# A hybrid decoder layer on one core: six prompt blocks for five, a third accumulation mix, the chunk inverse by I - P, a shorter ranking

## The chip, the core and the metric

The kernel runs as one program on one core of a Trainium2 chip. Time is device time in microseconds (us) of one execution. TensorE is PE in the profile (its weight loads are PEld), VectorE is DVE, ScalarE is ACT, GpSimd is POOL, and SyncE (SP) issues most of the direct DMAs. All data are 32-bit floats; PE leaves two records for one such matmul.

## What is computed

1024 prompt tokens and 8 x 4 sample tokens go through one layer: a combined projection, sliding-window attention and an RWKV-7 recurrence side by side, gates, an output projection, and then a PEER layer, which picks for every token and each of 8 heads 16 of 16384 experts and needs each expert's two rows (u and v, 1024 numbers each):

```python
h = rms_norm(x, g1); proj = h @ w_in + b_in                     # q, k, v, RWKV columns, gates
att = window_attn(q, k, v)                                      # window 128, sinks
S = S * w - (S @ kk) (kk * a)^T + v k^T; y = S @ r              # per token and head
x = x + (gate_a * (att @ w_up_a) + gate_b * (rw @ w_up_b)) @ w_o
s = (rms_norm(x, g2) @ w_query) against sub_keys                # 8 heads x 2 halves x 128 keys
idx, gate = top 16 of the 16 x 16 best pairs, softmax           # per token and head
x = x + sum_k gate_k * gelu(u[idx_k] . h2) * v[idx_k]
```

A prompt state S starts from zero, a sample's from the given state. Weight matrices that the tokens share are 68 pieces of 128 x 1024 numbers (524 KB each), the expert rows 8 KB for each token, head and choice.

## The kernel before

Two streams of work share the five engines. The **front** does the dense layer for one block of tokens after another. `BLOCK_TILES` says how many tiles of 128 tokens a block has, (1, 2, 2, 2, 1); the last block also has the 32 sample tokens, and two stages of its own (`datt`, decode attention, and `dec`, the sample recurrence). A block goes through `norm`, `proj`, `att`, `el`, `ch`, `out`, `merge`, `op`, `qy`, and loads all 68 weight pieces again, four at a time in `weights_in`. Six fences a block let the stages share memory: at a fence every engine waits for the other four.

The **experts** run in 528 slots. A unit is one head of one tile (66 units, the samples in the last two), a slot two of its 16 choices. For each choice POOL fetches 128 rows of 8 KB by an indirect DMA into `ring` (ten buffers, L2077), DVE forms the dot product with the token (L2203: two records each, so four records a slot), ACT makes the weight (gelu, times the gate), and the v half is added up either by PE, with a diagonal matrix that ACT builds (L2272, L2304), or by DVE (`accumulate`, L2102). Ahead of that DVE ranks each unit's scores in five steps (`keys_first` to `ids_second`). A tile's experts can start when its block has left `qy`, so block 0 runs with no experts beside it, and the last tile's experts with no front.

Each engine has one program. `interleave` writes it from both streams: the table `FETCHED` says at which slot a block's front shall have come to its `qy`, `SHARES` splits the slots between two entries over the stages, and a front step is written behind the slot that the resulting `pace` gives. `MIXES` says by stage which of eight rows in turn PE and which DVE accumulates; `owner` reads it.

The recurrence runs in chunks of 64 tokens, two a tile. A chunk inverts a triangular matrix per head by five levels (`NL`); a level on one half of the heads was, on PE, ACT, PE, DVE in turn:

```python
z = mm(b_p[h][...], self.alv[...], x_of(l), ...)                      # PE: P = A X
e.copy(self.Pm[h][:], bank[3 * h][:, 0:2, :])                         # ACT L1383
mm(bank[1 + h][...], y_of(l), p_, ...); z = mm(..., p_, y_of(l), ...) # PE
e.tensor_tensor(self.XY[h][:, part, :], self.XY[h][:, part, :],
                bank[1 + h][:, part, :], ALU.subtract)                # DVE L1724
```

Of the kernel before, what the change touches and what calls it, by code (L numbers as in the profile page):

```python
# [7 lines left out]
ALU = mybir.AluOpType  # L8
# [5 lines left out]
P = 128  # L14
# [21 lines left out]
NL = LEVELS - 1  # L36
PH, NKEY, TOPK = 8, 128, 16
# [5 lines left out]

BLOCK_TILES = (1, 2, 2, 2, 1)
NBK = len(BLOCK_TILES)
# [9 lines left out]
AHEAD = 8  # L55
# [64 lines left out]
HEAD_QY = 23  # L120
FETCHED = (0, 48, 172, 298, 430)

# [73 lines left out]
RANKED = rankings()  # L196
# [9 lines left out]
def late(s):  # L206
# [55 lines left out]
class Program:  # L262
# [64 lines left out]
    def signals(self):  # L327
# [60 lines left out]
            "hrow_in", "x2_in", "found", "keys_used", "idx_by")  # L388
        self.exp_by, self.gate_by, self.dots_by, self.xa, self.wt_by = self.sems(
            "exp_by", "gate_by", "dots_by", "xa", "wt_by")  # L390
        self.diag_by, self.pe_acc, self.dve_acc, self.gf_in, self.sh_in = self.sems(
            "diag_by", "pe_acc", "dve_acc", "gf_in", "sh_in")
        self.tile_done, self.x2_by, self.ss_by, self.root_by, self.inv_by = self.sems(
            "tile_done", "x2_by", "ss_by", "root_by", "inv_by")
        self.y_by2, self.y_out = self.sems(
            "y_by2", "y_out")
        self.sc_in = self.sems("sc_in0", "sc_in1")
# [822 lines left out]
    def front_act(self, e):  # L1220
# [5 lines left out]
        for q in range(NBK):  # L1226
# [140 lines left out]
            for c in range(prompt(q) // CH):  # L1367
# [11 lines left out]
                for n in range(NL):  # L1379
                    yield A + 9 + 4 * n  # L1380
# [123 lines left out]
    def front_dve(self, e):  # L1504
# [13 lines left out]
        for q in range(NBK):  # L1518
# [168 lines left out]
            for c in range(prompt(q) // CH):  # L1687
# [13 lines left out]
                for h in range(2):  # L1701
# [10 lines left out]
                                ).then_inc(self.c_masked, 1)  # L1712
                for n in range(NL):
                    if n + 1 < NL:
                        yield A + 9 + 4 * n
                        level_mask(C, n + 1)
                    yield A + 11 + 4 * n
                    for h in range(2):
                        e.wait_ge(self.c_xy[h], NL * C + n + 1)
                        e.wait_ge(self.c_masked, 4 * (C + 1))  # L1720
                        if n:
                            e.wait_ge(self.c_xyby[h], NL * C + n)
                        part = slice(0 if n + 1 < NL else 2, 4)
# [383 lines left out]
    def experts_dve(self, e):  # L2107
# [3 lines left out]
        def keys_first(u):  # L2111
            z = u % 2
            e.wait_ge(self.sc_in[z], 16 * (u // 2 + 1))
            e.sem_inc(self.passed, 1)
            for half in range(2):
                ch(e.max(out=sv[:, half, 0:8], in_=sc[:, z, half, :]))
            ch.settle()
            e.sem_inc(self.passed, 1)
            for half in range(2):
                ch(e.max_index(out=si[:, half, 0:8], in_max=sv[:, half, 0:8], in_values=sc[:, z, half, :]))  # L2120
                n = ch(e.match_replace(out=sm[:, half, :], in_to_replace=sv[:, half, 0:8], in_values=sc[:, z, half, :],
                                       imm_value=-3.0e38))
            ch.settle()
            e.sem_inc(self.keys_used, 1)

        def keys_second(u):
# [6 lines left out]
            for half in range(2):  # L2133
                ch(e.max_index(out=si[:, half, 8:16], in_max=sv[:, half, 8:16], in_values=sm[:, half, :]))
            ch(e.tensor_tensor(self.cand[:].rearrange("p (a b) -> p a b", a=TOPK),
                               sv[:, 0, :].unsqueeze(2).to_broadcast([P, TOPK, TOPK]),
                               sv[:, 1, :].unsqueeze(1).to_broadcast([P, TOPK, TOPK]), ALU.add))
# [19 lines left out]
        def ids_first(u):  # L2157
# [5 lines left out]
            ch.settle()  # L2163
            for half in range(2):
                ch(e.tensor_tensor(self.hot[:, half],
                                   self.ranksf[:, half, :].unsqueeze(2).to_broadcast([P, TOPK, TOPK]),
                                   self.iota[:].unsqueeze(1).to_broadcast([P, TOPK, TOPK]), ALU.is_equal))
# [17 lines left out]
        for s in range(NSLOT + 2):  # L2185
# [3 lines left out]
            if s < NSLOT:  # L2189
                if j == 0:  # L2190
                    e.wait_ge(self.exp_by, u + 1)
                    y = u % AHEAD
                    e.reciprocal(self.den[:, y, :], self.den[:, y, :]).then_inc(self.gate_by, 1)
                    e.wait_ge(self.gate_by, 2 * u + 1)
                    e.tensor_scalar(self.gate[:, z, :], self.ex[:, y, :], self.den[:, y, :], None, ALU.mult
                                    ).then_inc(self.gate_by, 1)
                    if u % PH == 0:
# [40 lines left out]
    def experts_act(self, e):  # L2238
        ch = Chain(e, self.xa)

        def exps(u):
            y = u % AHEAD
            e.wait_ge(self.idx_by, u + 1)
            e.activation(self.ex[:, y, :], self.bs[:], ACT.Exp, bias=self.nmax[:], accum_out=self.den[:, y, :]
                         ).then_inc(self.exp_by, 1)

        yield 0.0
        exps(0)
        for s in range(1, NSLOT + 2):
# [24 lines left out]
            if s == NSLOT + 1 or (s - 1) % (PH * SLOTS) == 0 and 1 < s <= TILES * PH * SLOTS + 1:  # L2274
# [169 lines left out]
```

## Time and profile before

| | us |
|---|---|
| median of three runs | 4100.89 (4096.45 to 4111.73) |
| profiled execution, its own time | 4104.47 |
| its span, first to last instruction | 4102.6 |
| busy: PE / DVE / ACT / POOL | 3199.2 (78%) / 2894.5 (71%) / 1476.5 (36%) / 1511.7 (37%) |
| moved by DMA | 1379.87 MB, 336 GB/s over the span |
| of it the rows of the experts | 1107.36 MB |

No engine is busy throughout, so the table alone names no bound. It is read by stage, in stretches cut where PE begins a block's stage. A row of such a view has the stretch, its length, the busy time of the engines with their records, the clock that TensorE was granted as a share of full speed, the busy share of the 16 DMA engines and what they moved in GB/s. Restricted to the line of the dot products, its record count over four is the number of slots that the experts advanced in that stretch.

### The profile page before, as it was taken

The numbers are of one execution on the slowest core, as the hardware profiler recorded it, in microseconds if no ns is written. First come the engines' busy times: TensorE is split into PE (matmuls) and PEld (weight loads), VectorE is DVE, ScalarE is ACT, GpSimd is POOL, SyncE is SP. The second block draws the span as 40 slices with busy tenths as digits, with TensorE's granted clock in tenths as the row PEclk, the third lists the DMA queues.
The fourth block names the chain that finished last, engine by engine and source line by source line (L and its number), as shares of the span: only waits on it lengthen the run. The fifth ranks groups of instructions, "written<-read, shape, count | busy, mean of one in ns | idle before, by whom it ended". The sixth has DMA issues, their size and how long they took to land.

```text
span 4102.6 us, 43359 instructions
## 1 busy us (share of the span) xinstructions
PE 3199.2 (78%) x13269; PEld 2126.9 (52%) x13269; DVE 2894.5 (71%) x5996; ACT 1476.5 (36%) x3912; POOL 1511.7 (37%) x1346
## 2 busy tenths in 40 slices
PE   6877879986977889877977889868668778776676
PEld 5755557754644667455535666546235446342221
DVE  2413668645887899767887889678668787587676
ACT  3212443322454235323452345324442235233232
POOL 0100153112336643232356633324355453334343
PEclk8888989998988999999888999979779879989888
DMA  4167745778997899999988899999979899999998
GB/s 150 40 245 289 252 180 203 276 293 345 385 372 298 329 364 410 404 380 376 397 335 322 338 370 421 394 384 411 364 268 364 344 354 401 395 420 420 412 421 325
DMA packets 262970, 1379.87 MB, mean 336 GB/s; under 512 B 33913, under 2 KB 70521, under 8 KB 126402
## 3 DMA queue, kind: packets, MB, share of 16 engines
q0 software_dynamic: 152064, 1107.36, 67.2%
q1 hardware_dynamic: 110674, 269.74, 17.8%
q8 instruction: 106, 1.74, 0.2%
q14 instruction: 126, 1.03, 0.1%
HBM read 1345.31 MB, written 32.70 MB: 336 GB/s over the span
## 4 chain that ended last, share of the span: by engine, by line
PE 35%; DMA 25%; DVE 16%; issue 9%; POOL 5%; ACT 3%; SPq 1%; DVEq 0%; POOLq 0%; ACTq 0%
DMA ring<-in_uv_dram,expert_id 16%; PE acc L2304 11%; DMA weights_in<-in_w_all_dram 5%; PE front L811 5%; PE front L1067 5%; DVE ring L2203 5%; PE front L1122 3%; DVE y_dve L2102 3%; POOL ring L2077 2%; PE front L1085 2%; DMA score_rows<-score_out 2%; PE front L792 1%; PE front L993 1%; DMA s_unit<-score_rows 1%; PE front L1003 1%
## 5 line engine op out<-in xcount | busy, mean ns | idle before, releaser
L2077 POOL DMA_INDIRECT ring<-in_uv_dram,expert_id x1056 | 1231.3, 1166 | 2421.8 <-PE acc L2304 1511.0
L2304 PE MATMUL acc<-ring,diag 128*128 128x512 f32 (+1 forms) x2616 | 1351.7, 657 | 277.4 <-ACT diag L2272 183.9
L2203 DVE CUSTOM_DVE_ANT_0 ring<-ring,h_tile 128x1024 f32<-128x1024 f32 x1056 | 1301.6, 1250 | 353.5 <-DMA ring<-in_uv_dram,expert_id 282.5
L2304 PEld LDWEIGHTS acc<-ring,diag 128*128 128x128 f32 (+1 forms) x2616 | 511.3, 206 | 881.3 <-issue 507.2
L2102 DVE SCALAR_TENSOR_TENSOR y_dve<-ring,weights,y_dve 128x1024 f32<-128x1024 f32 x393 | 516.5, 1314 | 57.9 <-ACT weights L2260 50.1
L2256 ACT ACTIVATE acts<-dots 128x2 f32<-128x2 f32 x528 | 107.3, 203 | 915.8 <-DVE dots L2203 849.1
L811 PE MATMUL front<-hT,weights_in 128*128 128x257 f32 (+6 forms) x1600 | 311.5, 352 | 27.1 <-DVE hT L1529 22.7
L1122 PE MATMUL front<-h2T,weights_in 128*128 128x256 f32 (+2 forms) x1280 | 263.9, 364 | 69.0 <-DMA weights_in<-in_w_all_dram 68.3
L811 PEld LDWEIGHTS front<-hT,weights_in 128*128 128x128 f32 (+2 forms) x1600 | 267.8, 192 | 82.9 <-DVE hT L1529 25.9
L1122 PEld LDWEIGHTS front<-h2T,weights_in 128*128 128x128 f32 x1280 | 229.7, 209 | 112.5 <-issue 91.6
L2272 ACT ACTIVATE diag<-ident,weights 128x128 f32<-128x128 f32 x629 | 235.0, 391 | 89.6 <-PE acc L2304 65.6
L2260 ACT ACTIVATE weights<-acts,gate 128x1 f32<-128x1 f32 x1056 | 254.1, 288 | 17.4
L1067 PE MATMUL front<-hT_again,weights_in 128*128 128x256 f32 (+2 forms) x1280 | 239.8, 344 | 5.2 <-DMA weights_in<-in_w_all_dram 3.8
L1067 PEld LDWEIGHTS front<-hT_again,weights_in 128*128 128x128 f32 x1280 | 212.4, 192 | 36.4 <-issue 11.8
L2256 ACT ACT_TABLE_LOAD x143 | 183.5, 1283 | 4.7 <-DVE dots L2203 2.2
L1085 PE MATMUL front<-weights_in,big 128*128 128x512 f32 (+1 forms) x288 | 144.5, 656 | 51.0 <-DMA weights_in<-in_w_all_dram 34.6
L993 PE MATMUL front<-ch_xy,ch_alv 128*128 128x128 f32 x640 | 102.4, 299 | 53.3 <-DVE ch_brk L1710 32.0
L1383 ACT COPY ch_p<-front 128x256 f32<-128x256 f32 x160 | 59.4, 372 | 229.8 <-PE front L993 228.0
L993 PEld LDWEIGHTS front<-ch_xy,ch_alv 128*128 128x128 f32 x640 | 86.8, 199 | 88.0 <-issue 76.1
L1724 DVE TENSOR_TENSOR ch_xy<-ch_xy,front 128x512 f32<-128x512 f32 (+1 forms) x160 | 96.9, 628 | 44.0 <-PE front L1003 43.6
L1085 PEld LDWEIGHTS front<-weights_in,big 128*128 128x128 f32 (+1 forms) x288 | 55.9, 201 | 137.1 <-issue 79.3
L1003 PE MATMUL front<-ch_xy,ch_p 128*128 128x128 f32 x640 | 119.8, 281 | 0.1
(347 smaller groups left out, 4164.3 us busy)
## 6 DMA issues: line engine op xcount, KB each, us to landing
weights_in<-in_w_all_dram SPq DMA_DIRECT2D x340, 512.0 KB, 8.2
ring<-in_uv_dram,expert_id POOLq DMA_INDIRECT x1056, 11.7
s_unit<-score_rows SPq DMA_DIRECT2D x66, 128.0 KB, 10.2
score_rows<-score_out SPq DMA_DIRECT2D x64, 128.0 KB, 9.4
sub_keys<-in_sub_keys_dram SPq DMA_DIRECT2D x5, 1024.0 KB, 18.9
h_tile<-in_final_g_dram SPq DMA_DIRECT2D x9, 512.0 KB, 8.7
x_rows<-in_x_dram SPq DMA_DIRECT2D x8, 512.0 KB, 13.5
x_rows<-x_rows SPq DMA_DIRECT2D x8, 512.0 KB, 7.1
```

Of the source, the lines that this page charges most:

```text
L811: z = mm(fb[0:rows, m % 4, lo:1 + N], w[:, k, 0:rows], self.hT[:, k, lo:1 + N], start=(k == 0), stop=(k == KT - 1))
L993: z = mm(b_p[h][:, l % 2, :], self.alv[:, (NL * C + n) % 2, l, :], x_of(l), start=True, stop=True)
L1067: z = mm(fb[:, s % FB, 0:N], w[:, at + k, :], of[:, k, 0:N], start=(k == 0), stop=(k == count - 1))
L1085: z = mm(fb[0:n, 2 * tl + d, :], merged[:, k, tl * P:tl * P + n], w[:, d * 512:(d + 1) * 512], start=(k == 0), stop=(k == KT - 1))
L1122: z = mm(fb[:, hc % 2, 0:N], w[:, k, :], self.h2T[:, k, 0:N], start=(k == 0), stop=(k == KT - 1))
L2077: e.indirect_dma_start(out=self.ring[:, kk % RING, :], out_offset=None, in_=self.i["uv"], in_offset=bass.IndirectOffsetOnAxis(ap=self.idx[ ...
L2102: e.scalar_tensor_tensor(out=self.ya[:], in0=v, scalar=w, in1=self.ya[:], op0=ALU.mult, op1=ALU.add).then_inc(self.dve_acc, 1)
L2203: n = e.tensor_tensor_reduce(part, part, self.hrow[:, m % 2, :], 1.0, 0.0, ALU.mult, ALU.add, self.dot[:, z, k:k + 1])
L2256: ch(e.activation(self.act[:, z, ks], self.dot[:, z, ks], ACT.Gelu))
L2260: e.mul(self.wt[:, z, k:k + 1], self.act[:, z, k:k + 1], self.gate[:, z, k:k + 1]).then_inc(self.wt_by, 1)
L2272: e.mul(self.diag[:, (n - 1) % 4, 0:w], places[:], self.wt[:, z, k:k + 1]).then_inc(self.diag_by, 1)
L2304: z = e.matmul(self.acc[0:n, d, :], self.diag[:, (at - 1) % 4, 0:n], self.ring[:, kk % RING, D + d * 512:D + (d + 1) * 512], start=first, ...
```

## The change

Four things are changed together.

1. `BLOCK_TILES` is (1, 1, 2, 2, 1, 1): the first block of two tiles becomes one of one tile, the last of two tiles too, and there are six blocks. All 68 pieces are loaded once more. `FETCHED` is new to match.
2. `owner` has a third kind of mix, `GROWING`: between two entries of `FETCHED` where the front's block is larger than the block whose experts run, DVE accumulates seven of eight rows, whatever the stage. That holds for slots 50 to 109.
3. A level of the inverse has P replaced by I - P: DVE forms it as it leaves PSUM (128x256), and the new X and Y, which PE now gives whole, are copied by ACT (128x512). The engines' turns are PE, DVE, PE, ACT.
4. The ranking: ACT takes over the cast of the indices, the negated maximum and the product of exponentials and reciprocal, and two compares on DVE become one of double size. Two semaphores (`si_by`, `sif_by`) order the cast.

```diff
-BLOCK_TILES = (1, 2, 2, 2, 1)
+BLOCK_TILES = (1, 1, 2, 2, 1, 1)
-FETCHED = (0, 48, 172, 298, 430)
+FETCHED = (0, 50, 110, 232, 358, 430)
+GROWING = "dve dve dve dve dve pe dve dve"
 def owner(kk):
+    if any(FETCHED[q - 1] <= kk // 2 < FETCHED[q] and BLOCK_TILES[q - 1] < BLOCK_TILES[q] for q in range(1, NBK)):
+        return GROWING.split()[k % 8]
 # ACT, a level of the inverse
-                        e.wait_ge(self.c_p[h], NL * C + n + 1)
-                        e.copy(self.Pm[h][:], bank[3 * h][:, 0:2, :]).then_inc(self.c_pby[h], 1)
+                        e.wait_ge(self.c_xy[h], NL * C + n + 1)
+                        e.copy(self.XY[h][:, part, :], bank[1 + h][:, part, :]).then_inc(self.c_xyby[h], 1)
 # DVE, a level of the inverse
-                        e.tensor_tensor(self.XY[h][:, part, :], self.XY[h][:, part, :], bank[1 + h][:, part, :],
-                                        ALU.subtract).then_inc(self.c_xyby[h], 1)
+                        e.tensor_tensor(self.Pm[h][:], two(self.ident[:], 2), bank[3 * h][:, 0:2, :], ALU.subtract
+                                        ).then_inc(self.c_pby[h], 1)
 # DVE, ranking and gate
-            ch(e.tensor_copy(self.sif[:], si[:]))
-            ch(e.tensor_scalar(self.nmax[:], self.bs[:, 0:1], -1.0, None, ALU.mult))
-                    e.tensor_scalar(self.gate[:, z, :], self.ex[:, y, :], self.den[:, y, :], None, ALU.mult
 # ACT, ranking and gate
+            e.copy(self.sif[:], self.si[:]).then_inc(self.sif_by, 1)
+            ch(e.mul(self.nmax[:], self.bs[:, 0:1], -1.0))
+                    ch(e.mul(self.gate[:, z, :], self.ex[:, u % AHEAD, :], self.den[:, u % AHEAD, :]))
```

What the tables give, in slots beside each part of the front (`norm` with `proj`, `att` with `el` and `datt`, `ch`, `dec`, `out` with `merge`, `op` with `qy`), worked out from `FETCHED` and `SHARES`:

| block (tiles) | norm, proj | att, el | ch | dec | out, merge | op, qy | all |
|---|---|---|---|---|---|---|---|
| before 1 (2) | 7 | 10 | 15 | - | 8 | 16 | 56 |
| before 2 (2) | 19 | 24 | 39 | - | 19 | 24 | 125 |
| before 3 (2) | 18 | 25 | 39 | - | 20 | 28 | 130 |
| before 4 (1 and samples) | 15 | 26 | 27 | 23 | 15 | 29 | 135 |
| after 1 (1) | 8 | 10 | 14 | - | 7 | 9 | 48 |
| after 2 (2) | 9 | 12 | 20 | - | 10 | 17 | 68 |
| after 3 (2) | 18 | 24 | 38 | - | 19 | 31 | 130 |
| after 4 (1) | 20 | 23 | 33 | - | 18 | 18 | 112 |
| after 5 (1 and samples) | 9 | 15 | 15 | 13 | 9 | 25 | 86 |

Ahead of the first row stand 3 slots before and 5 after (the rest of block 0's `qy`), behind the last 79 in both. DVE accumulates 402 of the 1056 rows before and 457 after; of the 120 rows of slots 50 to 109 it has 39 before and 101 after.

ACT in the first chunk of block 0 (names that begin with `ch_` are the chunk's buffers, `front` is PSUM, `xN` a count of like instructions), before:

```order
L1378 COPY ch_kT<-front 128x512
L1378 COPY ch_vT<-front 128x512
L1383 COPY ch_p<-front 128x256 x10
L1388 COPY ch_r<-front 128x512
L1390 COPY ch_apt<-front 128x512
```

and after:

```order
L1381 COPY ch_kT<-front 128x512
L1381 COPY ch_vT<-front 128x512
L1387 COPY ch_xy<-front 128x512 x8
L1387 COPY ch_xy<-front 128x256 x2
L1392 COPY ch_r<-front 128x512
```

ACT keeps ten copies a chunk; eight of them are now twice as wide.

DVE in a chunk of the first block of two tiles (L2203 and `ISA` are dot products of the experts, L2102 DVE's own accumulations, `ch_alv` the level masks), before:

```order
L2203 ISA dots 128x1
L1724 TENSOR_TENSOR ch_xy<-ch_xy,front 128x512 x2
L2203 ISA ring,dots<-ring,h_tile 128x1024
L2203 ISA dots 128x1
L1684 TENSOR_TENSOR ch_alv<-ch_araw,level_masks 128x512
L2102 SCALAR_TENSOR_TENSOR y_dve<-ring,weights,y_dve 128x1024
L1724 TENSOR_TENSOR ch_xy<-ch_xy,front 128x512 x2
L1684 TENSOR_TENSOR ch_alv<-ch_araw,level_masks 128x512
L1724 TENSOR_TENSOR ch_xy<-ch_xy,front 128x512 x2
L2203 ISA ring,dots<-ring,h_tile 128x1024
```

and after:

```order
L2203 ISA dots 128x1
L1721 TENSOR_TENSOR ch_p<-ident,front 128x256 x2
L1688 TENSOR_TENSOR ch_alv<-ch_araw,level_masks 128x512
L2102 SCALAR_TENSOR_TENSOR y_dve<-ring,weights,y_dve 128x1024 x2
L1721 TENSOR_TENSOR ch_p<-ident,front 128x256 x2
L1688 TENSOR_TENSOR ch_alv<-ch_araw,level_masks 128x512
L2203 ISA ring,dots<-ring,h_tile 128x1024
L2203 ISA dots 128x1
L2203 ISA ring,dots<-ring,h_tile 128x1024
L2203 ISA dots 128x1
L1721 TENSOR_TENSOR ch_p<-ident,front 128x256 x2
```

Between two levels DVE now has two dot products or two accumulations, where it had one of either; its own step of a level is half as wide and stands ahead of the mask.

## Rows read from the trace of the kernel before

**Rows 1.** Windows, dot products only, block 1: stretch, length, DVE busy (records), clock, DMA

```profile
362.60:460.40 97.80, 15.51 (x25) 0.97 0.73 259
460.40:571.90 111.50, 26.12 (x44) 0.76 0.59 217
571.90:734.10 162.20, 40.28 (x59) 0.99 0.54 195
734.10:845.30 111.20, 18.66 (x33) 0.97 0.74 267
845.30:1018.50 173.20, 40.95 (x69) 0.87 0.88 345
```

**Rows 2.** Windows, all instructions: PE, PEld, DVE, ACT, POOL; block 1's ch, then out, merge

```profile
571.90:734.10 162.20, 150.12 (x1029) 124.66 (x1030) 123.75 (x217) 50.46 (x140) 56.93 (x54) 0.99 0.54 195
734.10:845.30 111.20, 102.17 (x429) 83.23 (x428) 63.70 (x132) 40.85 (x70) 16.78 (x16) 0.97 0.74 267
```

**Rows 3.** Windows, dot products only: block 2, block 3, the stretch behind the front

```profile
1018.50:1883.50 865.00, 309.06 (x498) 0.90 0.91 365
1883.50:2766.20 882.70, 319.97 (x520) 0.89 0.93 372
...
3663.00:4102.60 439.60, 200.26 (x328) 0.87 0.97 397
```

**Rows 4.** Windows, all instructions, block 0: norm and proj; att, el; ch; out, merge

```profile
16.00:63.80 47.80, 43.34 (x348) 42.28 (x348) 12.06 (x38) 14.50 (x38) 0.00 (x0) 0.96 0.68 222
63.80:116.40 52.60, 24.59 (x97) 18.37 (x97) 16.81 (x26) 22.77 (x51) 16.81 (x24) 0.60 0.09 28
116.40:184.90 68.50, 63.15 (x481) 58.03 (x481) 29.75 (x50) 17.09 (x38) 5.97 (x8) 0.96 0.00 1
184.90:237.50 52.60, 48.44 (x400) 47.44 (x400) 14.09 (x33) 9.75 (x20) 0.00 (x0) 0.94 0.74 245
```

**Rows 5.** Windows, dot products only, block 4: proj; att, datt, el; ch; dec; out, merge; op, qy

```profile
2766.20:2876.20 110.00, 36.14 (x60) 0.93 0.99 401
2876.20:3073.20 197.00, 70.19 (x112) 0.79 0.84 319
3073.20:3226.10 152.90, 68.00 (x108) 0.90 0.92 372
3226.10:3386.70 160.60, 55.55 (x84) 0.78 0.84 328
3386.70:3481.30 94.60, 32.65 (x55) 1.00 0.99 400
3481.30:3663.00 181.70, 64.78 (x107) 0.90 1.00 406
```

**Rows 6.** The same view, datt of block 4 alone

```profile
2971.40:3023.10 51.70, 16.61 (x28) 0.83 0.75 276
```

**Rows 7.** Groups by line and shape, whole span: busy us, mean ns of one

```profile
L2304 PE MATMUL acc<-ring,diag 128*128 128x512 f32 (+1 forms) x2616 | 1351.7, 657 | 277.4 <-ACT diag L2272 183.9 <-SPq L566 69.6 <-DVE x L2227 11.5
L2102 DVE SCALAR_TENSOR_TENSOR y_dve<-ring,weights,y_dve 128x1024 f32<-128x1024 f32 x393 | 516.5, 1314 | 57.9 <-ACT weights L2260 50.1 <-SPq L566 6.0 <-DVE att_sx L1593 0.2
...
L1724 DVE TENSOR_TENSOR ch_xy<-ch_xy,front 128x512 f32<-128x512 f32 x128 | 84.6, 682 | 39.6 <-PE front L1003 39.2
...
L1724 DVE TENSOR_TENSOR ch_xy<-ch_xy,front 128x256 f32<-128x256 f32 x32 | 12.3, 413 | 4.4 <-PE front L1003 4.4
...
L1383 ACT COPY ch_p<-front 128x256 f32<-128x256 f32 x160 | 59.4, 372 | 229.8 <-PE front L993 228.0
...
L1390 ACT COPY ch_apt<-front 128x512 f32<-128x512 f32 x16 | 9.4, 585 | 14.5 <-PE front L1013 14.5
...
L2195 DVE TENSOR_SCALAR gate<-exp_s,gate_den 128x16 f32<-128x16 f32 x66 | 17.3, 262 | 2.3
```

**Rows 8.** Groups of POOL's operand builds, block 0's ch and block 3's ch

```profile
L1937 POOL TENSOR_TENSOR ch_ab<-big,headones 128x256 f32<-128x256 f32 x2 | 1.4, 727 | 9.8 <-PE front L982 9.8
...
L1937 POOL TENSOR_TENSOR ch_kb<-big,headones 128x256 f32<-128x256 f32 x6 | 10.1, 1707 | 0.0
```

More of the change, by code:

```diff
@@ L388, in signals @@
             "hrow_in", "x2_in", "found", "keys_used", "idx_by")
[L389 to L396, printed above, removed]
+        self.exp_by, self.gate_by, self.si_by, self.sif_by, self.dots_by = self.sems(
+            "exp_by", "gate_by", "si_by", "sif_by", "dots_by")
+        self.xa, self.wt_by, self.diag_by, self.pe_acc, self.dve_acc = self.sems(
+            "xa", "wt_by", "diag_by", "pe_acc", "dve_acc")
+        self.gf_in, self.sh_in, self.tile_done, self.x2_by, self.ss_by = self.sems(
+            "gf_in", "sh_in", "tile_done", "x2_by", "ss_by")
+        self.root_by, self.inv_by, self.y_by2, self.y_out = self.sems(
+            "root_by", "inv_by", "y_by2", "y_out")
         self.sc_in = self.sems("sc_in0", "sc_in1")
@@ L1379, in front_act @@
                 for n in range(NL):
-                    yield A + 9 + 4 * n
+                    yield A + 11 + 4 * n
                     for h in range(2):
-                        e.wait_ge(self.c_p[h], NL * C + n + 1)
-                        e.copy(self.Pm[h][:], bank[3 * h][:, 0:2, :]).then_inc(self.c_pby[h], 1)
+                        e.wait_ge(self.c_xy[h], NL * C + n + 1)
+                        part = slice(0 if n + 1 < NL else 2, 4)
+                        e.copy(self.XY[h][:, part, :], bank[1 + h][:, part, :]).then_inc(self.c_xyby[h], 1)
                 yield A + 29
@@ L1713, in front_dve @@
                 for n in range(NL):
+                    yield A + 9 + 4 * n
+                    for h in range(2):
+                        e.wait_ge(self.c_p[h], NL * C + n + 1)
+                        e.tensor_tensor(self.Pm[h][:], two(self.ident[:], 2), bank[3 * h][:, 0:2, :], ALU.subtract
+                                        ).then_inc(self.c_pby[h], 1)
                     if n + 1 < NL:
-                        yield A + 9 + 4 * n
+                        yield A + 10 + 4 * n
                         level_mask(C, n + 1)
[L1717 to L1723, printed above, removed]
-                        e.tensor_tensor(self.XY[h][:, part, :], self.XY[h][:, part, :], bank[1 + h][:, part, :],
-                                        ALU.subtract).then_inc(self.c_xyby[h], 1)
                 yield A + 37
@@ L2118, in keys_first @@
             e.sem_inc(self.passed, 1)
+            if u:
+                e.wait_ge(self.sif_by, u)
             for half in range(2):
@@ L2134, in keys_second @@
                 ch(e.max_index(out=si[:, half, 8:16], in_max=sv[:, half, 8:16], in_values=sm[:, half, :]))
+            ch.settle()
+            e.sem_inc(self.si_by, 1)
             ch(e.tensor_tensor(self.cand[:].rearrange("p (a b) -> p a b", a=TOPK),
@@ L2163, in ids_first @@
             ch.settle()
[L2164 to L2167, printed above, removed]
+            ch(e.tensor_tensor(self.hot[:].rearrange("p a k r -> p (a k) r"),
+                               self.ranksf[:].rearrange("p a k -> p (a k)").unsqueeze(2)
+                               .to_broadcast([P, 2 * TOPK, TOPK]),
+                               self.iota[:].unsqueeze(1).to_broadcast([P, 2 * TOPK, TOPK]), ALU.is_equal))
         def ids_second(u):
             ch.settle()
+            e.wait_ge(self.sif_by, u + 1)
             ch(e.tensor_tensor(self.hot[:], self.hot[:], self.sif[:].unsqueeze(2).to_broadcast([P, 2, TOPK, TOPK]),
@@ L2239, in experts_act, with ids_cast @@
         ch = Chain(e, self.xa)
+        def ids_cast(u):
+            e.wait_ge(self.si_by, u + 1)
+            e.copy(self.sif[:], self.si[:]).then_inc(self.sif_by, 1)
         def exps(u):
@@ L2247, in experts_act @@
         yield 0.0
+        ids_cast(0)
         exps(0)
@@ L2284, in experts_act @@
             for v in range(1, NU):
+                if RANKED[v][1] == s - 1:
+                    yield s + 0.85
+                    ids_cast(v)
                 if RANKED[v][STEPS - 1] == s - 1:
```

6 lines of the change are left out of this document (3 added, 3 removed).

## The prediction

> **What bounds the kernel now.** I read the time as a row of stretches, one per part of a block's front, and in each the length, the slots that the experts advanced (records over four) and the share of DMA and engines. The front comes first: at 362.6 us block 0's is done but for its end, with 4 slots run. Then three regimes show.
>
> Block 1 [rows 1] takes 97.8 + 111.5 + 162.2 + 111.2 + 173.2 = 655.9 us for 57.5 slots, 11.4 us a slot. DMA is busy 54 to 88% there, so the rows are not what is short. PE is: 150.1 of 162.2 us in the chunks and 102.2 of 111.2 in the merge, 92 to 93% [rows 2].
>
> Blocks 2 and 3 take 865.0 us for 124.5 slots and 882.7 for 130, at a DMA share of 0.91 and 0.93 [rows 3]. Against block 1, 67 slots more cost 209.1 us: beside a front of two tiles a slot costs 3.12 us. Block 4 (one tile, the samples) sums to 896.8 us for 131.5 slots; its parts with weight loads have a DMA share of 0.99 to 1.00 at 400 to 406 GB/s, its attention and recurrence 0.84 to 0.92 [rows 5]. The last stretch has no front: 439.6 us for 82 slots, DMA 0.97 [rows 3].
>
> So the early part has DMA to spare and no PE, the late part the reverse. The sum of the span is 362.6 + 655.9 + 865.0 + 882.7 + 896.8 + 439.6 = 4102.6; I put the new lengths in its place. The profiled execution took 4104.5, 1.9 over its span, and 3.6 over the median.
>
> **The change, stretch by stretch.** The slots are those of the table in the section on the change. What the sixth block adds is one pass over 68 pieces of 524 KB, 35.7 MB, and the latency of one more front. At 401 GB/s [rows 5] the bytes alone are 89 us if DMA is full beside them and nothing if it is idle.
>
> *Start.* One slot more beside the end of block 0's `qy`: 362.6 becomes 367.
>
> *New block 1, one tile, 48 slots.* For one tile there are two measured ends: block 0, with no slot [rows 4], and block 4 [rows 5]. The straight line between them is the upper bound, since the first slots fill idle time; the lower is PE's own work (the front's, and 2.07 us for a row that PE accumulates: 1351.7 us over 2616 records, four a row [rows 7]) at the 93% that block 1 reached.
> - norm, proj, 8 slots: line 47.8 + 8 x 62.2 / 15 = 81; PE (43.3 + 9 x 2.07) / 0.93 = 67; I take 71, as DMA has a third of its time free in the near end.
> - att, el, 10 slots: line 52.6 + 10 x 144.4 / 28 = 104 (too high, as block 4's row holds the decode attention); below 52.6 it can't go, and PE is idle in half of that. I take 83.
> - ch, 14 slots: line 68.5 + 14 x 84.4 / 26.75 = 113; PE (63.2 + 14 x 2.07) / 0.93 = 99; I take 101.
> - out, merge, 7 slots: line 74; PE (48.4 + 6 x 2.07) / 0.93 = 65; I take 69.
> - op, qy, 9 slots: from above block 1's 173.2 at 17.25 slots less 8.25 x 3.12, 147, for two tiles; from below block 4's 181.7 at 26.75 less 17.75 slots at 5.2 us (2.1 MB each at 406 GB/s), 89. I take 113.
>
> Sum 437. All lower ends together are 373 and all upper ones 519; they won't fall together, and I carry about half of either, 395 to 480.
>
> *New block 2, two tiles, 68 slots.* With the old mix it is block 1's 655.9 + 10.5 x 3.12 = 689. `GROWING` gives DVE 107 of its 136 rows; the old share of block 1 (51 of 112) would give 62. So 45 rows leave PE, 45 x 2.07 = 93 us, and cost DVE 45 x 1.314 = 59 [rows 7]. If PE ended everything 93 would be gained, if DVE does, something is lost. DVE was busy 123.8 of 162.2 us in the chunks [rows 2], and gets there 20 more accumulations (26 us) and 5 slots of dots (5 x 2.66 = 14), less the inverse's gain of 9: 155 us, which at 93% is 166. So the chunks stay near their length while taking 5 slots more, and where PE had front work alone (proj, merge) rows come nearly free. I take 41 of the 93: 648, bounds 595 and 689.
>
> *New block 3, two tiles, 130 slots*, as the old block 3: 882.7, less what the inverse and the ranking give back (next), 873.
>
> *The inverse and the ranking.* A level's halves cost DVE 682 ns and ACT 372 before; now DVE about 413 (its 128x256 form of the same subtraction) and ACT 585 (a 128x512 copy out of PSUM) [rows 7]. Per half 56 ns of the chain's 1054 go, and DVE is relieved of 8 x 269 = 2.2 us a chunk, 34 us in 16 chunks. ACT's 27 us more lie in its idle time, as it is busy 50 of 162 us [rows 2]. The ranking relieves DVE of 262 ns a unit for the gate, plus three lesser savings that I bound by nothing and by as much again each: 17 to 69 us in 66 units. Both pay only where DVE ends a wait. I count 9 us in block 3 and 10 for the ranking everywhere else. The new waits: DVE's `keys_first` waits for ACT's cast of the unit before, and its `ids_second` for that of its own unit; the cast is written one slot behind its ranking step, three slots before it is wanted, so on DVE nothing waits with the dot products queued behind. ACT's gate product stands between gelu and the weights, once a unit, in the chain to the diagonals; DVE took 262 ns for it [rows 7]. I count nothing, and 17 us (66 times that) if nothing hides it.
>
> *New block 4, one tile, 112 slots.* Block 4 of before less `dec` (160.6 us, 21 slots) and `datt` (51.7 us, 7 slots [rows 6]) is 684.5 us for 103.5 slots; 8.5 more at 5.2 us make 729, and 128 columns for 160 in the matmuls take some 12 off: 717. From below, 112 x 2.1 + 36 = 271 MB at 406 GB/s are 668; from above 745.
>
> *New block 5, one tile and the samples, 86 slots.* Block 4 of before less 45.5 slots: at 3.12 us each 755, at DMA's 5.2 us 660. Its rows are at 0.84 to 1.00 of DMA, so the first slots taken away are worth 5.2; further down the front alone sets the length. I take 4.7: 683.
>
> *Behind the front* nothing moves but the ranking: 438.
>
> Sum: 367 + 437 + 648 + 873 + 717 + 683 + 438 - 10 = 4153 for the span; plus 1.9, less 3.6 to the median, 4151.
>
> **A rule against the change.** POOL's operand builds for a chunk take 727 ns in block 0 with no experts and 1707 in block 3 [rows 8]: beside DVE's dots and accumulations they are held up. The Trainium skill, SBUF — State Buffer, section Who interferes with whom, says why: a VectorE instruction with two SBUF inputs and a GpSimd instruction that reads SBUF exclude each other for the whole instruction. The rows agree. By it each of the 45 rows moved to DVE in block 2 could hold POOL by up to the 0.98 us between the two rows, 44 us at most, were POOL on the path there; the sum by that would be 4195, inside the range below.
>
> **Rivals.**
> - *PE's relief pays in full* (faster). Block 1's rows show PE as the wall at 93%. If short blocks swallow slots in their gaps down to PE's own work, new block 1 is 395, new block 2 is 595, new block 5 is 665: 4151 - 42 - 53 - 18 = 4038. It decides if DVE stays under some 85% in block 2's chunks.
> - *The extra pass is hidden* (no change). Its bytes fall into a part that now runs at 195 to 267 GB/s. Then new block 1 and block 5 come out at 415 and 655, as DMA's spare time pays for the pass: 4101. For it speaks DMA's share of 0.54 there; against it that each of the late blocks is near full.
> - *Every slot costs its 3.12 us in short blocks too* (slower than my sum). The engines take turns in a chunk, PE, DVE, PE, ACT, and each waits for what is queued ahead on the next; DVE now has two dots or two accumulations, 2.6 us, between levels. Then block 2 is 689, block 5 755, block 1 460: 4151 + 41 + 72 + 23 = 4287.
>
> **How the numbers follow.** My sum has 0.44, the relief in full 0.22, the hidden pass 0.19, turns everywhere 0.15. The bounds of blocks 1, 2, 4 and 5 (some 40, 50, 35 and 40 to a side) seldom fall together; with the rivals I set the range from 4040 to 4230. A measurement of this kernel tells about 0.5% from no change: faster means under 4080, slower over 4121. Faster 0.24, the same 0.19, slower 0.57.
>
> **What would show it.** The changed profile should have its first dense block after 362 us in about 440 us with PE over 80%, the two-tile block behind it in about 650 with DVE above PE's share of accumulations, in `ch` above 90%; the old 11.4 us a slot should be about 9 in both. If block 2 ends under 610, relief is worth more than I gave; if block 5 takes over 720 or block 4 over 740, the sixth pass costs more. ACT copies of XY should take about 0.59 us. I am wrong altogether if the stretch of 82 slots behind the front changes its length by over 10 us.

## The result and the profile after

| | before | after |
|---|---|---|
| median, us | 4101.58 (4 runs) | 4237.18 (4 runs, 4233.84 to 4239.91) |
| ratio, with its 95% interval | | 1.0327 [1.0306, 1.0348] |
| profiled execution / its span | 4104.47 / 4102.6 | 4237.58 / 4235.8 |
| busy PE / DVE / ACT / POOL | 3199.2 / 2894.5 / 1476.5 / 1511.7 | 3191.9 / 2917.3 / 1544.6 / 1491.1 |
| moved by DMA | 1379.87 MB | 1418.38 MB |

The change is slower by 3.3%, where 1.2% was forecast; the time lies 7 us over the upper end of the range. No engine's total explains the 133 us of span: PE's busy time fell by 7 us and DVE's rose by 23. In PE's total two things offset each other: its accumulations took 88 us less (1351.7 in [rows 7], 1263.5 below), and the rest of its work, with one more pass, took nearly as much more. The stretches of after, cut as before where PE begins a block's `norm`, in the view of the dot products alone (DVE busy with its records, four a slot; clock; DMA share; GB/s), answer to [rows 3]: block 1, 2, 3, 4, 5, and behind the front.

```profile
369.20:804.90 435.70, 116.61 (x192) 0.89 0.86 334
804.90:1481.80 676.90, 171.90 (x276) 0.86 0.77 294
1481.80:2365.10 883.30, 318.87 (x520) 0.90 0.93 371
2365.10:3078.90 713.80, 271.22 (x444) 0.86 0.98 397
3078.90:3798.70 719.80, 204.45 (x328) 0.85 0.80 309
3798.70:4235.80 437.10, 200.47 (x328) 0.87 0.97 400
```

| stretch | forecast | measured | |
|---|---|---|---|
| start | 367 | 369.2 | +2 |
| block 1, one tile | 437 | 435.7 | -1 |
| block 2, two tiles | 648 | 676.9 | +29 |
| block 3, two tiles | 873 | 883.3 | +10 |
| block 4, one tile | 717 | 713.8 | -3 |
| block 5, one tile and samples | 683 | 719.8 | +37 |
| behind the front | 438 | 437.1 | -1 |
| ranking elsewhere | -10 | in the rows above | +10 |

Blocks 2 and 5 make 66 of the 83 us by which the sum missed. Neither is short of DMA: 294 and 309 GB/s, against 371 and 397 in blocks 3 and 4. Block 5 by parts, to hold against [rows 5] (norm, proj; att, datt, el; ch; dec; out, merge; op, qy):

```profile
3078.90:3163.70 84.80, 19.46 (x33) 0.94 0.94 372
3163.70:3316.60 152.90, 42.31 (x66) 0.77 0.66 244
3316.60:3427.90 111.30, 39.01 (x62) 0.92 0.83 309
3427.90:3553.50 125.60, 31.44 (x48) 0.70 0.63 237
3553.50:3634.80 81.30, 19.20 (x32) 0.96 0.89 341
3634.80:3798.70 163.90, 53.04 (x88) 0.90 0.94 377
```

Slots taken away gave, part by part, (110.0 - 84.8) / 6.75 = 3.7 us each in norm and proj, 3.8 in att to el, 3.6 in ch, 3.9 in dec, 2.3 in out and merge, 3.7 in op and qy. No part gives the 4.7 that I took for all, and the three parts whose DMA share was 0.99 to 1.00 before (norm and proj, out and merge, op and qy) give no more than the others. In the attention and the recurrence the DMA share fell from 0.84 and 0.92 to 0.66 and 0.83.

Block 2 with all engines (PE, PEld, DVE, ACT, POOL): att; ch; out and merge. The last two answer to [rows 2].

```profile
900.70:993.10 92.40, 44.05 (x141) 24.60 (x141) 70.82 (x155) 52.08 (x130) 23.60 (x23) 0.67 0.67 255
1041.80:1209.10 167.30, 137.24 (x981) 122.10 (x981) 144.56 (x230) 57.39 (x146) 81.57 (x62) 0.94 0.64 239
1209.10:1313.00 103.90, 95.19 (x409) 79.93 (x409) 75.98 (x144) 42.74 (x75) 22.70 (x20) 0.95 0.86 328
```

In the chunks PE went from 150.1 of 162.2 us (93%) to 137.2 of 167.3 (82%), DVE from 76% to 86%. The wall at PE is gone, and neither engine reaches 93%. The attention shows a longer wait: PE stands idle for the softmax's result from ACT. The longest of PE's waits in that stretch (total, times, longest one):

```profile
PE front L876 <- ACT probs L1295: 32.5, 4, 11.6
```

The same wait in block 1 of before:

```profile
PE front L873 <- ACT probs L1292: 9.7, 3, 4.8
```

Two things can lengthen it: DVE, which feeds the softmax, has more accumulations ahead of it, and the end of an expert tile now falls into the attention. There ACT, ahead of a softmax in its program, waits for DVE's sum of that tile (`x`):

```profile
ACT y_dve L2288 <- DVE x L2227: 10.0, 1, 10.0
```

The groups of after that answer to [rows 7]: PE's and DVE's accumulations, ACT's copy and DVE's subtraction in the inverse.

```profile
L2316 PE MATMUL acc<-ring,diag 128*128 128x512 f32 (+1 forms) x2396 | 1263.5, 668 | 252.7 <-ACT diag L2281 187.4
...
L2102 DVE SCALAR_TENSOR_TENSOR y_dve<-ring,weights,y_dve 128x1024 f32<-128x1024 f32 x448 | 586.3, 1309 | 130.7 <-ACT weights L2269 105.4
...
L1387 ACT COPY ch_xy<-front 128x512 f32<-128x512 f32 x128 | 74.8, 586 | 190.2 <-PE front L1006 190.2
L1721 DVE TENSOR_TENSOR ch_p<-ident,front 128x256 f32<-128x256 f32 x160 | 63.4, 417 | 40.8 <-PE front L996 40.4
```

The single instructions cost what was assumed: 586 and 417 ns, against 585 and 413. DVE's accumulations wait 105 us for weights from ACT, 50 before.

### The profile page after: what moved, and what is told of

Its sections match the earlier page's. It is cut to its first block and busy times, and to the rows that moved or that the text cites. A ratio compares the mean times of both kernels' runs of the same rounds, so it can differ in the third digit from the quotient of the medians.

```text
span 4235.8 us, 44882 instructions
## 1 busy us (share of the span) xinstructions
PE 3191.9 (75%) x14091; PEld 2171.3 (51%) x14091; DVE 2917.3 (69%) x5869; ACT 1544.6 (36%) x4163; POOL 1491.1 (35%) x1362
## 2 busy tenths in 40 slices
DMA packets 278976, 1418.38 MB, mean 335 GB/s; under 512 B 35290, under 2 KB 76890, under 8 KB 142403
## 5 line engine op out<-in xcount | busy, mean ns | idle before, releaser
L2203 DVE CUSTOM_DVE_ANT_0 ring<-ring,h_tile 128x1024 f32<-128x1024 f32 x1056 | 1291.7, 1241 | 321.1 <-DMA ring<-in_uv_dram,expert_id 247.9
L2316 PE MATMUL acc<-ring,diag 128*128 128x512 f32 (+1 forms) x2396 | 1263.5, 668 | 252.7 <-ACT diag L2281 187.4
L2316 PEld LDWEIGHTS acc<-ring,diag 128*128 128x128 f32 (+1 forms) x2396 | 471.6, 210 | 817.3 <-issue 468.8
L2102 DVE SCALAR_TENSOR_TENSOR y_dve<-ring,weights,y_dve 128x1024 f32<-128x1024 f32 x448 | 586.3, 1309 | 130.7 <-ACT weights L2269 105.4
L814 PE MATMUL front<-hT,weights_in 128*128 128x257 f32 (+9 forms) x1920 | 319.0, 324 | 42.3 <-DVE hT L1533 26.2
L814 PEld LDWEIGHTS front<-hT,weights_in 128*128 128x128 f32 (+2 forms) x1920 | 285.0, 194 | 89.7 <-DVE hT L1533 29.0
L1125 PE MATMUL front<-h2T,weights_in 128*128 128x128 f32 (+2 forms) x1536 | 277.2, 340 | 60.7 <-DMA weights_in<-in_w_all_dram 59.3
L1070 PE MATMUL front<-hT_again,weights_in 128*128 128x128 f32 (+2 forms) x1536 | 257.3, 327 | 52.8 <-DMA weights_in<-in_w_all_dram 28.3
L1070 PEld LDWEIGHTS front<-hT_again,weights_in 128*128 128x128 f32 x1536 | 234.3, 202 | 83.0 <-issue 64.8
L2281 ACT ACTIVATE diag<-ident,weights 128x128 f32<-128x128 f32 x574 | 213.9, 391 | 67.1 <-PE acc L2316 24.8
L1387 ACT COPY ch_xy<-front 128x512 f32<-128x512 f32 (+1 forms) x160 | 86.6, 543 | 219.5 <-PE front L1006 218.7
L1006 PE MATMUL front<-ch_xy,ch_p 128*128 128x128 f32 x640 | 124.5, 290 | 11.8 <-DVE ch_p L1721 11.5
L1422 ACT ACTIVATE sig<-front,b_gate 128x128 f32<-128x128 f32 (+2 forms) x96 | 39.1, 408 | 230.1 <-PE front L1070 229.6
## 6 DMA issues: line engine op xcount, KB each, us to landing
s_unit<-score_rows SPq DMA_DIRECT2D x66, 128.0 KB, 10.8
```

The source lines that it names most:

```text
L814: z = mm(fb[0:rows, m % 4, lo:1 + N], w[:, k, 0:rows], self.hT[:, k, lo:1 + N], start=(k == 0), stop=(k == KT - 1))
L1070: z = mm(fb[:, s % FB, 0:N], w[:, at + k, :], of[:, k, 0:N], start=(k == 0), stop=(k == count - 1))
L1125: z = mm(fb[:, hc % 2, 0:N], w[:, k, :], self.h2T[:, k, 0:N], start=(k == 0), stop=(k == KT - 1))
L2102: e.scalar_tensor_tensor(out=self.ya[:], in0=v, scalar=w, in1=self.ya[:], op0=ALU.mult, op1=ALU.add).then_inc(self.dve_acc, 1)
L2203: n = e.tensor_tensor_reduce(part, part, self.hrow[:, m % 2, :], 1.0, 0.0, ALU.mult, ALU.add, self.dot[:, z, k:k + 1])
L2281: e.mul(self.diag[:, (n - 1) % 4, 0:w], places[:], self.wt[:, z, k:k + 1]).then_inc(self.diag_by, 1)
```

## The experiments

The kernel before was timed in each job beside the others: 4108.3 us beside e1 to e4, 4108.0 beside e5 to e8, 4099.8 beside e9 to e12, 4106.8 beside e13 and e14. Times are medians of 4 runs, of 10 for e11 and e12.

**What each part of the change is worth: e1 and e2.** e1 is after with the blocks of before and without the third mix:

```diff
-BLOCK_TILES = (1, 1, 2, 2, 1, 1)
+BLOCK_TILES = (1, 2, 2, 2, 1)
-FETCHED = (0, 50, 110, 232, 358, 430)
+FETCHED = (0, 48, 172, 298, 430)
-        return GROWING.split()[k % 8]
```

> Five blocks and their table as before, no third mix; only the inverse by I - P and the shorter ranking. If the sixth block is what costs (theory A), these two parts alone give back 0 to 20 us of the 4101: 4080 to 4101. If the inverse's new turns of DVE and ACT are what costs (theory B), 16 chunks get longer and the time is 4130 or more.

4085.98 us, 0.994 [0.9923, 0.9956]: inverse and ranking give back 22 us. e2 is after without the third mix (the last line of that diff alone).

> The changed kernel without the third mix: rows of slots 50 to 109 fall to PE and DVE as elsewhere. My prediction gave the mix 41 us; the traces of both kernels say that the two-tile block took 677 us where the line of 3.12 us a slot gives 692, so some 15: 4245 to 4260. If the mix itself hurts (theory C), the time falls under 4225.

4263.31 us, 1.0373 [1.0354, 1.0393]. So at equal mixes the sixth block costs 4263 - 4086 = 177 us, and the mix gives 26 back (after was timed in another job; by the ratios to before it is 19). PE is busy 3190.0 us in e1 and 3266.9 in e2, so 77 of the 177 us are busy time of PE and 100 are its waiting; DVE's busy time rises by 14. Block 2 of e2 (dot products):

```profile
801.20:1506.70 705.50, 167.04 (x276) 0.90 0.75 282
```

and its chunks with all engines:

```profile
1040.60:1217.90 177.30, 162.23 (x1045) 132.09 (x1046) 125.61 (x220) 61.72 (x161) 62.85 (x62) 0.94 0.60 219
```

With the old mix block 2 takes 705.5 us, not the 689 of my line, and the mix takes off 28.6, not 41. PE is back at 162 of 177 us (91%).

**Where the third mix pays: e3 and e4.** e3 leaves it out of the attention and the elementwise stage, where after showed the longer wait:

```diff
-    if any(...):
+    if any(...) and stage_at(kk // 2 + 1) not in ("att", "el"):
```

> The changed kernel, with the third mix left off in att and el of the two-tile block. There PE waited 36 us for ACT's probabilities (13 before), and att took 92.4 us for 9.9 slots where the old line gives 73. If DVE's added accumulations delay the softmax, 10 to 20 us come back: 4217 to 4227. If the tile's end that now falls into att is the reason, nothing: 4237.

4240.70 us, 1.032 [1.0302, 1.0337]: no gain. Block 2 was 4.9 us shorter (672.0), and later blocks gave it back. PE's wait for the softmax in e3's block 2, and in that of e2, which has no third mix at all:

```profile
PE front L877 <- ACT probs L1296: 20.8, 4, 11.2
```

```profile
PE front L873 <- ACT probs L1292: 17.0, 3, 11.2
```

So about half of after's 32.5 us is there without the mix. In both runs ACT waits 8.1 us for the tile's end, which speaks for the second reason of the expectation. e4 is e1 with the third mix, in slots 0 to 47.

> Five blocks as before, inverse and ranking new, and the third mix, which then holds for slots 0 to 47 beside block 1 of two tiles. If PE is the wall there (92 to 93% busy), taking some 35 rows off it shortens block 1 by up to 70 us; by what the mix did in the changed kernel, 10 to 25 under e1. If DVE's turns are the wall, no gain or a loss.

4085.68 us, 0.9933 [0.991, 0.9956]: the same as e1. Blocks 1 to 3 of e1 and of e4 (dot products):

```profile
359.70:1017.20 657.50, 140.06 (x228) 0.91 0.70 260
1017.20:1871.40 854.20, 307.70 (x496) 0.90 0.92 370
1871.40:2746.20 874.80, 319.50 (x520) 0.89 0.94 375
```

```profile
358.50:1005.40 646.90, 141.16 (x228) 0.86 0.71 264
1005.40:1861.20 855.80, 307.41 (x496) 0.90 0.92 369
1861.20:2744.10 882.90, 320.69 (x520) 0.89 0.93 372
```

Block 1 fell by 10.6 us, and the three blocks behind it took 11.4 us more (854.2 + 874.8 + 901.2 against 855.8 + 882.9 + 902.9). What gave it back there was not pursued; each length is of one profiled execution, and e4's four runs lie 15 us apart, so neither figure is sure.

**Bytes or turns: e5 to e7.** The pieces from the second block on are loaded in their first eighth, with all waits kept; in six blocks (e5, 1262 MB), in five (e6, else as e4; 1255 MB), and for block 5 alone (e7).

```diff
-e.dma_start(self.W[:, n % WBUF, :, :], i["w_all"][n % PIECES])
+part = slice(0, 1) if n >= PIECES else slice(None)      # e7: if n // PIECES == 5
+e.dma_start(self.W[:, n % WBUF, part, :], i["w_all"][n % PIECES][:, part, :])
```

> The changed kernel, but from the second block on each shared weight piece is loaded only in its first eighth (the rest of the buffer keeps older weights, so five passes of 35.7 MB become 4.5 MB; the loads and their waits stay, and the sum computed is another one). Read against its five-block partner with the same cut. Theory L (the sixth block costs the latency of one more front, engines waiting on each other in turn): the difference between six and five blocks, 4237 - 4086 = 151 us with whole pieces, stays at 130 to 160. Theory B (it costs the bytes of one more pass, 35.7 MB at about 400 GB/s = 89 us): the difference falls to 55 to 85. In itself this kernel should come to some 3950 to 4080, since the parts at 400 GB/s or more become shorter.

> Five blocks as before, with the new inverse, ranking and the third mix, and the same cut: from the second block on each piece is loaded only in its first eighth (part of the weights left out). Four passes become light instead of five. Theory L: 130 to 160 us under the six-block partner. Theory B: 55 to 85 under it.

> The changed kernel with only block 5's pieces cut to an eighth (31 MB left out, the rest of each piece is older weights). Theory L (block 5 is long by its turns, its rows show 309 GB/s on average): 4225 to 4240, no more than 12 us gained. Theory B (block 5 is long by its second-to-last pass of bytes): 31 MB at 400 GB/s = 78 us, so 4150 to 4175.

4074.54, 3988.77 and 4210.01 us. Six and five are 86 us apart, between the ends of both theories: bytes are part of it and not all. Block 5 alone, without 31 MB of its 222:

```profile
3074.50:3773.40 698.90, 202.29 (x328) 0.86 0.74 276
```

21 us shorter, where 31 MB are 77 us at 405 GB/s. So most of block 5's length isn't DMA, and theory L was nearer there, though its 12 us were too few.

**The price of a slot: e8.** `FETCHED` is (0, 50, 110, 232, 338, 430): slots move from block 4 to block 5.

> The changed kernel with FETCHED's fifth number 338 for 358: 20 slots go from block 4 (397 GB/s on average) to block 5 (309 GB/s). If a slot taken from block 4 is worth 5.2 us and one given to block 5 costs the 3.58 that the trace of after gives, 20 x 1.6 = 32 us are gained: 4205. If slots cost the same in both, 4237. If block 4, shorter, falls on its front's own turns, a loss: up to 4260.

4229.90 us, 1.0311 [1.0281, 1.0341], which can't be told from after. Blocks 3, 4 and 5:

```profile
1478.00:2349.30 871.30, 310.77 (x508) 0.90 0.92 369
2349.30:3008.00 658.70, 232.93 (x380) 0.85 0.95 380
3008.00:3782.70 774.70, 251.39 (x404) 0.86 0.86 338
```

Block 4 lost 16 slots and 55.1 us, 3.4 each; block 5 got 19 for 54.9 us, 2.9 each. From there to before's 131.5 slots (896.8 us) are 30.5 more, at 4.0 each. The price falls with the slots, and nowhere on this way is its mean 4.7. This is the only other table for six blocks that was run, so that a better one exists isn't excluded.

**What is left when DMA is idle: e9, e10, e13, e14.** After the first ten fetches only half a row, 4 KB, is fetched (e9 six blocks, e10 five); e13 and e14 have both cuts. The view's rows are half as long and the index isn't doubled for it, so what comes is half a row of another expert and not, as the expectations say, the u half of the chosen one; the number of fetches and their bytes are as meant.

```diff
+part = slice(0, 2 * D if kk < RING else D)
+rows = self.i["uv"] if kk < RING else self.i["uv"].rearrange("n (a b) -> (n a) b", a=2)
-e.indirect_dma_start(out=self.ring[:, kk % RING, :], in_=self.i["uv"], ...)
+e.indirect_dma_start(out=self.ring[:, kk % RING, part], in_=rows, ...)
```

> The changed kernel, but of each expert row only the first half (the u part, 4 KB) is fetched after the first ten; the v part keeps older numbers, so another sum is computed. The rows' 1107 MB become some 555 MB and DMA is full nowhere; the pieces are whole. Read against its five-block partner. So far six and five blocks differ by 151 us, and by 86 when the pieces are cut to an eighth. Theory T (what remains without the bytes is engines waiting for one another in one more front): the difference is 75 to 110. Theory S (it is slots that short blocks delay, and the rows' own DMA that is then late): under 50. Theory F (a front's pass waits for its pieces whatever the rows do): over 135.

> Five blocks as before, with the new inverse, ranking and the third mix, and the same halved rows (the v part left out). Theory T: 75 to 110 us under the six-block partner. Theory S: under 50. Theory F: over 135.

> The changed kernel with both cuts at once: the pieces in their first eighth from the second block on, and of each row only the u half. DMA then moves about 1418 - 156 - 552 = 710 MB and stands idle half of the time everywhere. Read against its five-block partner. The difference of six and five is 151 us with nothing cut, 86 with the pieces cut, 140 with the rows cut. Theory P (what the halved rows left is 66 us of waiting for pieces, which come through four buffers at the pace of the front, and 74 of engines in turn): 60 to 85. Theory E (with DMA half idle the bytes cost nothing, and all 140 are engines in turn): 125 to 145.

> Five blocks as before, with the new inverse, ranking and the third mix, and both cuts. Theory P: 60 to 85 us under the six-block partner. Theory E: 125 to 145 under it. Against the same kernel with the rows cut alone (3719) the light pieces are worth 0 to 15 by E, some 60 by P.

| rows | pieces | six blocks, us (MB) | five blocks, us (MB) | difference |
|---|---|---|---|---|
| whole | whole | 4237 (1418) | 4086 (1380) | 151 |
| whole | an eighth | 4075 (1262) | 3989 (1255) | 86 |
| half | whole | 3858 (870) | 3719 (831) | 139 |
| half | an eighth | 3827 (714) | 3708 (707) | 119 |

(The first line is after and e4, of two jobs; by their ratios to before it would be 161.) With 7 MB between them and DMA idle for 31 to 60% of each block, six blocks still cost 119 us more. That is under the 125 to 145 of theory E and well over the 60 to 85 of theory P: the larger part isn't the pieces' bytes. The two don't add up: with whole rows the cut of the pieces takes 65 us off the difference, with half rows 20.

Where the 119 are, in the blocks behind the start with all engines. e13, blocks 1 to 5:

```profile
357.50:739.30 381.80, 329.82 (x1873) 245.99 (x1871) 278.76 (x593) 169.14 (x446) 133.12 (x129) 0.90 0.53 168
739.30:1376.90 637.60, 498.29 (x2376) 391.72 (x2376) 506.37 (x927) 248.73 (x596) 226.35 (x186) 0.88 0.46 148
1376.90:2211.40 834.50, 718.14 (x2880) 482.02 (x2880) 703.00 (x1429) 363.40 (x967) 364.74 (x308) 0.92 0.60 194
2211.40:2819.70 608.30, 489.93 (x2187) 316.64 (x2188) 543.22 (x1126) 281.10 (x783) 305.82 (x254) 0.89 0.69 220
2819.70:3489.10 669.40, 555.66 (x2585) 386.90 (x2583) 464.34 (x932) 254.06 (x709) 260.53 (x274) 0.87 0.52 166
```

e14, blocks 1 to 4:

```profile
356.60:963.30 606.70, 483.77 (x2349) 381.49 (x2348) 441.93 (x817) 229.73 (x537) 192.10 (x161) 0.88 0.40 129
963.30:1753.90 790.60, 698.55 (x2853) 473.83 (x2854) 674.80 (x1353) 359.25 (x937) 362.78 (x296) 0.93 0.61 197
1753.90:2562.50 808.60, 704.52 (x2873) 474.98 (x2872) 697.72 (x1402) 361.15 (x961) 369.78 (x308) 0.93 0.61 199
2562.50:3374.00 811.50, 673.25 (x2857) 436.60 (x2855) 660.02 (x1361) 346.77 (x983) 400.26 (x373) 0.89 0.63 202
```

Length less PE's busy time, summed, is 540 us in six blocks and 457 in five: 83 us more in which PE stands idle, and 32 us more in which it is busy. PE and DVE together are busy 1.74 and 1.73 times the length in e14's blocks 2 and 3 (two tiles, 124 slots and more) and 1.70 in e13's blocks 3 and 4, but 1.53 in e14's block 1, and 1.59, 1.58 and 1.52 in e13's blocks 1, 2 and 5. It goes by the slots and not by the tiles: e13's block 4 is one tile with 112 slots, e14's block 1 two tiles with 57. Five blocks have one such weak stretch, of 607 us; six have three, of 1689. A front with few slots beside it fills neither engine, and there are now more of them.

What ends PE's waits says the same. In after 126 us of them end with a weight piece and in e4 87, so 39 of the 149 us between the two spans are there; PE's busy time makes 40 (3151.9 to 3191.9), and the other 70 are waits of other kinds. In e13 and e14 no wait of PE is put down to a piece. The wait for ACT's diagonals and the one for the softmax grew most, in e13:

```profile
PE acc L2319 <- ACT diag L2284: 111.0, 66, 4.3
PE front L877 <- ACT probs L1296: 57.7, 9, 12.1
```

and in e14:

```profile
PE acc L2319 <- ACT diag L2284: 80.6, 52, 4.0
PE front L877 <- ACT probs L1296: 35.2, 11, 6.4
```

They make 53 us of the 117 between these two spans.

The plainest row is block 2's `ch` in e9, to hold against the 167.30 us of after above:

```profile
991.20:1158.50 167.30, 138.56 (x980) 123.23 (x980) 144.33 (x230) 57.21 (x145) 81.55 (x62) 0.94 0.38 120
```

DMA went from 239 to 120 GB/s, and the stretch kept its length to a tenth of a microsecond.

**The split of the 22 us, and a table for five blocks: e11, e12.** e11 is before with lines of the inverse alone:

```diff
-ACT: e.copy(self.Pm[h][:], bank[3 * h][:, 0:2, :])
-DVE: e.tensor_tensor(self.XY[h][:, part, :], self.XY[h][:, part, :], bank[1 + h][:, part, :], ALU.subtract)
+DVE: e.tensor_tensor(self.Pm[h][:], two(self.ident[:], 2), bank[3 * h][:, 0:2, :], ALU.subtract)
+ACT: e.copy(self.XY[h][:, part, :], bank[1 + h][:, part, :])
```

> The kernel before with the inverse by I - P alone, nothing else. With the ranking it gave 22 us. If the two give by the time that they take off DVE (34 us of inverse, 17 to 69 of ranking, both spread over the blocks), it is about half: 10 us under before. If the chain of the inverse, 56 ns shorter per half, counts in block 1 too, or ACT's turns come sooner, it gives most: 15 to 22. If only DVE's ranking stood on the path, 0 to 4.

4092.37 us, 0.998 [0.9968, 0.9992], 7 us gained. By difference (of two jobs) the ranking is worth some 15. e12 is e1 with `FETCHED = (0, 50, 176, 303, 434)`.

> Five blocks with the new inverse and ranking (4086), the old two mixes, and FETCHED (0, 50, 176, 303, 434): each block's front takes 2 to 5 slots more, 4 slots in all leave the stretch behind the front. There a slot takes 439.5 / 82 = 5.36 us; taken beside a front it costs 3 to 4. So 4 x 1.4 to 2.4 = 5 to 9 us gained: 4077 to 4081. If a tile's rankings come late for its first slots, nothing or a loss: 4086 to 4095.

4088.21 us, 0.997 [0.9957, 0.9982]: no gain over e1. The stretch behind the front fell to 408.9 us for 77.5 slots, as meant, but blocks 2 and 3 took more: block 3 902.5 us for 131 slots, where e1 has 874.8 for 130. So of the variants that leave nothing out e1 (and e4, equal to it) is the fastest, 0.6% under before.

## Why the prediction was wrong in size

- **Block 5, the largest miss (+37 us).** The term "I take 4.7" failed. It counted the first slots taken away at DMA's 5.2, because [rows 5] showed DMA at 0.84 to 1.00. Measured is 177.0 us for 49.5 slots, 3.6 each; e8 gives 4.0 for the upper part of the way and 2.9 for the lower. Neither the parts at 0.84 (3.8 and 3.9) nor those at 0.99 to 1.00 (3.7, 2.3, 3.7) gave back DMA's price: where DMA was full, a slot taken away didn't shorten the stretch by its DMA time, and e7 got 21 us for bytes worth 77. What ends each part in DMA's place wasn't taken apart. The count was off too: the 45.5 slots set the table's 86 for block 5 against the 131.5 measured before, where the table has 135. Counted alike, 49.5 slots at 4.7 would have made 664, so the smaller count hid part of the miss.
- **Block 2 (+29 us).** Two steps. The line "block 1's 655.9 + 10.5 x 3.12" was 16 us short: 3.12 is a mean over 67 slots, and e1's block 1 to e2's block 2 is 48 us for 12 slots, 4.0 each. And the credit of 41 of 93 us was 12 too high. Proj and merge by themselves gained (10.8 and 11.7 us from e2 to after), the chunks 10.0; the attention by itself lost 5.3, and its wait for ACT grew from 17.0 to 32.5. "The chunks stay near their length while taking 5 slots more" nearly held: 167.3 us, with 3.5 slots more than [rows 2]'s 162.2.
- **Inverse and ranking (+20 us in my table).** Their size was right: 22 us in five blocks against my 19. They came in blocks 2 and 3 of e1 (865.0 to 854.2, 882.7 to 874.8) and neither in its first two-tile block (655.9 to 657.5) nor in its one-tile block (896.8 to 901.2). Block 3 of after, 883.3 us for the 130 slots that took 882.7, shows nothing of it, and that of e4 (882.9) doesn't either. What it lost there wasn't tried and stays open.
- **Blocks 1 and 4, the start and the tail** came within 3 us. Block 1's parts did not: chunks 89.7 (101 forecast), attention and el 87.2 (83), out and merge 88.1 (69), op and qy 101 (113). Its sum is right because the misses cancel. Block 4's is in part luck as well: at e8's 3.4 us a slot the 7.5 slots that came are 26 us, not the 44 of 8.5 at 5.2, and the 12 us credited for narrower matmuls don't show (684.5 + 26 = 710, measured 713.8).
- **The sixth pass.** I counted its bytes at 0 to 89 us and named the latency of one more front beside them, but gave a front that fills no engine no price of its own. The runs put it the other way round: 177 us at equal mixes, and of 151 with the new mix, 119 stay when nearly all its bytes are gone.
- **Rivals.** "PE's relief pays in full" (4038) fell although its condition nearly held, DVE being at 86% in block 2's chunks: with PE's wall gone neither engine was full. "The extra pass is hidden" (4101) fell; cutting the pieces alone takes 65 us off the difference. "Every slot costs its 3.12 us" (4287) leaned the right way in blocks 2 and 5 and was too high in all three blocks: 436, 677 and 720 against 460, 689 and 755.
- **The signs that I set.** PE was busy 78% of new block 1 (over 80 expected) and DVE 86% of block 2's chunks (above 90 expected). A slot took 9.1 and 9.8 us in blocks 1 and 2 (about 9 expected), and the stretch behind the front changed by 2.5 us, within its 10.
- **The rule on the ports.** POOL's operand builds in block 2's chunks in after, and in e2, where DVE has 20 accumulations there and not 33:

```profile
L1937 POOL TENSOR_TENSOR ch_vb<-mix_v,headones 128x256 f32<-128x256 f32 x6 | 10.1, 1703 | 0.0
L1937 POOL TENSOR_TENSOR ch_kb<-big,headones 128x256 f32<-128x256 f32 x6 | 9.1, 1541 | 0.0
```

```profile
L1934 POOL TENSOR_TENSOR ch_kb<-big,headones 128x256 f32<-128x256 f32 x6 | 4.4, 753 | 0.0
L1934 POOL TENSOR_TENSOR ch_vb<-mix_v,headones 128x256 f32<-128x256 f32 x6 | 4.2, 725 | 0.0
```

These two doubled; the other two, `ch_ab` and `ch_bb`, went from 1289 and 1049 ns to 1196 and 1290, so all 24 builds took 33.9 us where e2 has 22.4. The Trainium skill, SBUF — State Buffer, section Who interferes with whom, says that a VectorE instruction with two SBUF inputs contends with a GpSimd instruction that reads SBUF, and the trace agrees in the sum. Of the up to 44 us that I allowed, 11.5 came. They cost nothing that can be seen: in that stretch PE's idle time is never ended by POOL, and the chunks got 10 us shorter.

## What to carry to other kernels

Price work that is moved out of a stretch at the load that the stretch will have. The price of a slot where DMA is full (5.2 us) came back in no part of block 5, not even in those where DMA had been full, and it fell as the stretch emptied (4.0, then 2.9). When a pass is split in two, ask first how much other work will stand beside each half: here two engines were busy 1.64 to 1.74 together in blocks with 112 slots and more and 1.5 to 1.6 in those with 48 to 82, and three such weak blocks for one cost more than the bytes. Time won early by a better mix (10.6 us in block 1 of e4) counts only if the stretches behind it don't give it back.

## What was not expected of the hardware

- Halving the rows' bytes took the stretch behind the front from 437 to 335 us and no further: 4.1 us a slot, with DVE busy for 90% of it and DMA for 79%. At whole rows DMA is the busiest (0.97), at half rows DVE, and the two lie only 1.2 us a slot apart. That stretch of e13, with all engines:

```profile
3489.10:3824.50 335.40, 254.83 (x520) 89.77 (x518) 302.37 (x614) 134.82 (x446) 198.19 (x157) 0.92 0.79 262
```

- With fewer slots beside it TensorE was granted less clock in `dec`: 0.70 for 12 slots in after, 0.78 for 21 before [rows 5], each a mean of stretches at its two levels of 1.2 and 2.4 GHz.
